# Weight pieces of a decoder-block kernel: the rows of each piece stored in memory in another order, and read back by a three-dimensional pattern

## The chip, the cores and the metric

The kernel runs on all 8 cores of one Trainium2 chip. Every core runs the same program on its own 32 of the 256 tokens, with its own copy of the inputs in device memory; the cores do not talk to each other. The metric is the device time in microseconds (us) of the slowest core.

## What the kernel computes

One decoder block, depth 1, on `x` of 1 x 256 x 2048 in float32:

- `h = rmsnorm(x)`; one combined projection `h @ w_in` gives the queries, three pairs of keys and values, branch gates, and the inputs `z`, `xbc` and `dt` of a state-space mixer and two merge gates.
- `o_nsa`: sparse attention with a compressed, a selected and a sliding-window branch, gated per head.
- `o_ssm`: Mamba-2 (a causal convolution, a chunked scan, a gated norm).
- `x = x + (sig(g_nsa) * o_nsa W_bn + sig(g_ssm) * o_ssm W_bs) W_out`.
- `x = x + PEER(rmsnorm(x))`: 8 heads choose 16 of 16,384 experts per token; an expert is a row of `peer_u` (dotted with `h`) and a row of `peer_v` (scaled and summed).
- A final rmsnorm.

Every weight is read once by each core, so that a core reads 260 MB from device memory in a run.

## The kernel before

The weights are cut on the host (`lay_out`, L1559) into **pieces** of 128 rows x 2048 float32, 1024 KB each, 8 KB a row: row p of a piece goes to partition p of the on-chip memory. `feature_tiles` (L1541) and `row_tiles` (L1546) make arrays of shape (pieces, 128, 2048), one array for each kind of weight; the kinds that are streamed this way are in `AT_KINDS` and get the prefix `w_`. There are 181 pieces: 180 full ones and one small one (`w_small`, 128 x 1280). `stream_order` (L84) writes their order out by hand: first the small one, then key, value, query and gate pieces mixed so that heavy pieces (which TensorE multiplies three times, in high and low halves) alternate with light ones, then `bn`, `bs`, `wo`, `wqa`, `wqb`.

The pieces go through a ring of `SLOTS` = 9 slots (`slot_ap`, L230). The program of SyncE (SP, L311 to L322) is short: it loads the transposed tokens `x_T` in four transfers of 512 KB, and then issues one transfer for each piece, in the order of `STREAM`. Ahead of transfer n it waits until piece n - 9 has been used up (`piece_used`, which TensorE counts up with its last matmul on a piece). Each transfer counts up the semaphore `landed` of its slot by 16, and TensorE, ScalarE and VectorE wait for that.

```
width = KT * SMALL if kind == "small" else PIECE
sp.dma_start(slot_ap(n, width), a[kind][i]).then_inc(landed[n % SLOTS], 16)
```

The destination `slot_ap(n, width)` is 128 partitions x 2048; the source `a[kind][i]` is one piece, 128 x 2048, contiguous. So both sides of the transfer count along one outer dimension of 128.

Heavy pieces are split by ScalarE (L829, high part) and VectorE (L1095, low part) and multiplied by TensorE at L351 and L368; light ones are multiplied at L392. After the last piece the experts are chosen (VectorE, L1425 to L1479), and GpSimd (POOL) fetches the 64 expert blocks into the same ring by indirect transfers (L818): 128 rows of 8 KB, each picked by its own index out of `peer_u` or `peer_v`. These two tables, the keys `sub_keys`, the tokens and the small tables are not in `AT_KINDS`.

Of the kernel before, what the change touches and what calls it, by code (L numbers as in the profile page):

```python
# [29 lines left out]
P = 128  # L30
# [31 lines left out]
SLOTS = 9  # L62
SMALL = SH + 3 * HEADS
QUARTERS, QUARTER = 4, 512
CHOICE_AT = 2
LEAD = 3
AFTER_X = 10
# [104 lines left out]
def build(nc, a):  # L172
    with ExitStack() as ctx:
# [3 lines left out]
        def sem(name):  # L177
            return ctx.enter_context(nc.semaphore(name))
# [51 lines left out]
        def slot_ap(n, width=PIECE):  # L230
            at = (n % SLOTS) * PIECE
            return ring[:, at:at + width]
# [24 lines left out]
        landed = [sem(f"landed{k}") for k in range(SLOTS)]  # L257
# [9 lines left out]
        def ev(name):  # L267

            if name not in E:
                E[name] = sem(name)  # L270
            return E[name]
# [39 lines left out]
        @block.sync  # L311
        def _(sp):
            for c in range(4):
                sp.dma_start(tok[:, c * 1024:(c + 1) * 1024], a["x_T"][c]).then_inc(x_in[c], 16)
            for n, (kind, i) in enumerate(STREAM):
                if n >= SLOTS:
                    sp.wait_ge(piece_used, n - SLOTS + 1)
                width = KT * SMALL if kind == "small" else PIECE
                sp.dma_start(slot_ap(n, width), a[kind][i]).then_inc(landed[n % SLOTS], 16)
            sp.wait_ge(ev("out_ready"), 1)  # L320
            sp.dma_start(a["out"], h2_row).then_inc(ev("stored"), 16)
            sp.wait_ge(ev("stored"), 16)  # L322
# [501 lines left out]
        def _(act):  # L824
# [203 lines left out]
            for e in range(EXPERTS):  # L1028
                if e == CHOICE_AT + 3:
                    act.wait_ge(ev("choice_in"), 2)  # L1030
# [14 lines left out]
        def _(v):  # L1045
# [376 lines left out]
            def best_keys(s):  # L1422
                v.wait_ge(ev("key_scores"), s + 1)
                v.wait_ge(ev("iota_made"), 1)
                st.apart(v.tensor_copy(sc, bank[5][:, 0:256]))  # L1425
                v.nop().then_inc(ev("key_scores_kept"), 1)
                halves = [(sc[:, c * P:(c + 1) * P], sc2[:, c * P:(c + 1) * P], sv[:, c * 16:(c + 1) * 16],
                           si[:, c * 16:(c + 1) * 16]) for c in range(2)]

                for x, y, val, at in halves:  # L1430
                    st.mark(v.max(val[:, 0:8], x))
                st.wait()
                v.nop(nofuse=True)
                for x, y, val, at in halves:
                    st.mark(v.max_index(at[:, 0:8], val[:, 0:8], x))
                    st.mark(v.match_replace(y, val[:, 0:8], x, FLOOR))
                st.wait()
                v.nop(nofuse=True)
                for x, y, val, at in halves:
                    st.mark(v.max(val[:, 8:16], y))  # L1440
                st.wait()
                v.nop(nofuse=True)
                for x, y, val, at in halves:
                    st.mark(v.max_index(at[:, 8:16], val[:, 8:16], y))

                st.wait()
                v.nop(nofuse=True)

            def best_pairs():
                st.apart(v.tensor_tensor(mat(cand), rows(sv[:, 0:16]), cols(sv[:, 16:32]), ALU.add))  # L1450
                st.mark(v.tensor_copy(sif, si))
                st.apart(v.max(best[:, 0:8], cand))
                st.mark(v.max_index(pos[:, 0:8], best[:, 0:8], cand))
                st.apart(v.match_replace(cand2, best[:, 0:8], cand, FLOOR))
                st.apart(v.max(best[:, 8:16], cand2))
                st(v.max_index(pos[:, 8:16], best[:, 8:16], cand2))
                st.mark(v.tensor_scalar(pa, pos, 4, None, ALU.logical_shift_right))
                st(v.tensor_scalar(pb, pos, 15, None, ALU.bitwise_and))
                st.mark(v.tensor_copy(paf, pa))
                st(v.tensor_copy(pbf, pb))  # L1460
# [40 lines left out]
            def pick_own(e):  # L1501

                v.wait_ge(ev("acted"), e + 1)
                if e >= 4:
                    v.wait_ge(ev("v_used"), e - 3)
                v.tensor_scalar(pick[:, (e % 4) * OWN:(e % 4 + 1) * OWN], same[:, 0:OWN], act_row[:, e:e + 1],
                                choice_gate[:, e:e + 1], ALU.mult, ALU.mult).then_inc(ev("picked"), 1)
# [3 lines left out]
            for e in range(EXPERTS):  # L1511
                u_dot(e)
                if e > 0:
                    pick_own(e - 1)
                if e == CHOICE_AT:
                    best_keys(1)
                elif e == CHOICE_AT + 1:
                    best_pairs()
                elif e == CHOICE_AT + 2:
                    experts_of(1)  # L1520
# [27 lines left out]
    return w.reshape(KT // per, per, P, -1).transpose(0, 2, 1, 3).reshape(KT // per, P, -1)  # L1548


def columns(x):
    return x.reshape(-1, P).T


def spread(x):
    return np.broadcast_to(x, (P, x.shape[-1]))


def lay_out(x, attn_norm, w_in, gate_bias, nsa_cmp_pos, nsa_cmp_w1, nsa_cmp_b1, nsa_cmp_w2, ssm_conv_w, ssm_conv_b,  # L1559
            ssm_dt_bias, ssm_a_log, ssm_d, ssm_norm, w_branch_nsa, w_branch_ssm, w_out, ffn_norm, peer_w_q,  # L1560
            peer_sub_keys, peer_u, peer_v, final_norm):

    at = np.cumsum([0, HEADS * HD, 6 * GROUPS * HD, 3 * HEADS, D, (X_T + 2 * B_T) * P, SH, 2 * D])
    q, kv, gates, z, xbc, dt, merge = (w_in[0][:, at[n]:at[n + 1]] for n in range(7))
    branch = lambda b, c: kv[:, (b * 2 + c) * GROUPS * HD:(b * 2 + c + 1) * GROUPS * HD]
    gates = gates.reshape(D, GROUPS, R, 3).transpose(0, 2, 1, 3).reshape(D, 3 * HEADS)
    cw = ssm_conv_w[0].reshape(CONV, X_T + 2 * B_T, P)
    par = np.concatenate([
        columns(attn_norm[0]), cw.transpose(2, 1, 0).reshape(P, -1), columns(ssm_conv_b[0]), nsa_cmp_b1[0].T,
        nsa_cmp_pos[0].transpose(2, 0, 1).reshape(P, 2 * CB), spread(ssm_dt_bias[0]), spread(ssm_a_log[0]),  # L1570
        spread(ssm_d[0]), nsa_cmp_w2[0].transpose(1, 0, 2).reshape(P, 2 * P)], axis=1)
    assert par.shape[1] == V_END
    shared = {
        "small": row_tiles(np.concatenate([dt, gates], axis=1), KT),
        "cmpk": feature_tiles(branch(0, 0)), "cmpv": feature_tiles(branch(0, 1)),
        "slck": feature_tiles(branch(1, 0)), "wink": feature_tiles(branch(2, 0)),
        "v": np.concatenate([row_tiles(branch(b, 1), 4) for b in (1, 2)]),
        "w1": nsa_cmp_w1[0].reshape(2, 4, 8, P, P).transpose(1, 3, 2, 0, 4).reshape(4, P, PIECE),
        "x": feature_tiles(xbc[:, 0:X_T * P]), "b": feature_tiles(xbc[:, X_T * P:(X_T + B_T) * P]),
        "c": row_tiles(xbc[:, (X_T + B_T) * P:], 4),  # L1580
        "q": row_tiles(q, 1), "z": row_tiles(z, 1), "mg0": row_tiles(merge[:, 0:D], 1), "mg1": row_tiles(merge[:, D:], 1),
        "bn": row_tiles(w_branch_nsa[0], 1), "bs": row_tiles(w_branch_ssm[0], 1), "wo": row_tiles(w_out[0], 1),
        "wqa": row_tiles(peer_w_q[0][:, 0:D // 2], 2), "wqb": row_tiles(peer_w_q[0][:, D // 2:], 2),
        "peer_u": peer_u[0],
        "peer_v": peer_v[0].reshape(-1, J, QUARTERS, P).transpose(0, 2, 1, 3).reshape(-1, D),
        "sub_keys": peer_sub_keys[0].transpose(3, 0, 1, 2).reshape(P, 2 * PH * NKEY),
        "blocks": (np.arange(J)[:, None] == np.arange(P)[None, :] // OWN).astype(np.float32),
        "row_par": np.concatenate([p.reshape(J, COLS) for p in (gate_bias[0, 0], gate_bias[0, 1], ssm_norm[0], ffn_norm[0],
                                                                final_norm)], axis=1),
    }  # L1590
    shared = {("w_" + n if n in AT_KINDS else n): np.ascontiguousarray(w) for n, w in shared.items()}
    each = []
    for core in range(CORES):
        table, key_table = core_tables(core)
        seen = np.concatenate([np.zeros((OWN_AT - core * OWN, D), np.float32), x[0][:(core + 1) * OWN]])
        each.append({"x": np.ascontiguousarray(seen.T.reshape(4, KT // 4, P, S).transpose(0, 2, 1, 3).reshape(4, P, KT // 4 * S)),
                     "given": np.pad(np.concatenate([par, table], axis=1), ((0, 0), (0, GIVEN - V_END - T_END))),
                     "key_table": key_table})
    return shared, each


AT_KINDS = {kind for kind, _ in STREAM}
# [17 lines left out]
```

## Time and profile before

| | us |
|---|---|
| median of 3 runs | 797.78 |
| lowest and highest | 797.67, 799.57 |
| the profiled execution: its time | 797.67 |
| the profiled execution: its span (core 1, the slowest) | 795.9 |
| spans of the 8 cores | 791.4 to 795.9 |

| engine | busy | share of the span |
|---|---|---|
| TensorE, matmuls (PE) | 560.8 us | 70% |
| TensorE, weight loads (PEld) | 352.8 us | 44% |
| VectorE (DVE) | 328.7 us | 41% |
| ScalarE (ACT) | 171.8 us | 22% |
| GpSimd (POOL) | 76.7 us | 10% |

The span runs from the first to the last instruction of a core; the time is 1.8 us more than that. A transfer is carried out by 16 DMA engines that work side by side; the profile counts them apart from the five compute engines, as the share of the 16 that is busy and as the gigabytes per second that they move. One record ("packet") is one row of a transfer, or the four bytes that count up its semaphore.

### The profile page before, as it was taken

How to read it: one execution, taken by the hardware profiler on the slowest of the kernel's cores; microseconds unless marked ns; L12 is line 12 of the kernel's file. 1: busy time of each engine (PE TensorE's matmuls, PEld its weight loads, DVE VectorE, ACT ScalarE, POOL GpSimd, SP SyncE). 2: the span in 40 equal slices, each digit the busy share in tenths (PEclk: the TensorE clock that was granted, in tenths of full speed). 3: DMA queues.
4: the chain of work that ended last, by engine and by line, in shares of the span. 5: the costliest groups of instructions: out<-in, count | busy, mean ns of one | idle time of the engine just before them, and what ended most of it. 6: DMA issues, size and time to landing. Idle time of an engine off the chain costs nothing.

```text
span 795.9 us, 10111 instructions; the slowest of 8 cores (791.4 to 795.9 us)
## 1 busy us (share of the span) xinstructions
PE 560.8 (70%) x4391; PEld 352.8 (44%) x4391; DVE 328.7 (41%) x513; ACT 171.8 (22%) x236; POOL 76.7 (10%) x84
## 2 busy tenths in 40 slices
PE   5799999989999999999886566565553333222334
PEld 4587877766578787787661201002211010000101
DVE  4835572435546566644450100001338533444332
ACT  3523231341434633222332000001101100000001
POOL 1200000000000000000000000000043322322330
PEclk9899999999999999999996855556655555555555
DMA  8999999999999999999999999999989999999995
GB/s 269 331 326 338 332 333 334 336 339 339 333 338 336 337 335 339 329 345 329 340 335 333 335 340 338 335 341 335 333 282 331 336 337 336 337 331 336 331 333 171
DMA packets 36684, 261.17 MB, mean 328 GB/s; under 512 B 4208, under 2 KB 4212, under 8 KB 5408
## 3 DMA queue, kind: packets, MB, share of 16 engines
q1 hardware_dynamic: 26784, 191.77, 71.6%
q0 software_dynamic: 9664, 68.21, 25.7%
q8 instruction: 35, 0.57, 0.3%
q10 hardware_dynamic: 192, 0.55, 0.2%
q14 instruction: 9, 0.07, 0.0%
HBM read 260.25 MB, written 0.26 MB: 327 GB/s over the span
## 4 chain that ended last, share of the span: by engine, by line
DMA 53%; PE 36%; DVE 6%; issue 3%; ACT 2%; POOL 0%; SPq 0%; DVEq 0%; POOLq 0%
PE bank L351 20%; DMA ring_sb<-peer_v,expert_sb 13%; DMA ring_sb<-peer_u,expert_sb 9%; PE bank L392 7%; DMA ring_sb<-w_wo 7%; DMA ring_sb<-w_x 5%; DMA ring_sb<-w_bn 3%; DMA ring_sb<-w_bs 3%; DMA ring_sb<-w_wqa 3%; DMA ring_sb<-w_wink 3%; DMA ring_sb<-w_b 3%; DMA ring_sb<-w_v 3%; PE bank L368 2%; DMA tok_sb<-x 1%; PE bank L749 1%
## 5 line engine op out<-in xcount | busy, mean ns | idle before, releaser
L1095 DVE TENSOR_TENSOR ring_lo_sb<-ring_sb,w_hi_sb 128x2048 fp32r<-128x2048 f32 x44 | 100.8, 2291 | 173.5 <-ACT w_hi_sb L829 173.2
L749 PE MATMUL bank<-ring_sb,pick_sb 128*32 128x256 f32 x496 | 60.0, 634 | 129.6 <-DMA ring_sb<-peer_v,expert_sb 129.6
L829 ACT ACTIVATE w_hi_sb<-ring_sb 128x2048 fp32r<-128x2048 f32 x44 | 84.1, 1911 | 192.5 <-DMA ring_sb<-w_x 82.8
L392 PE MATMUL bank<-ring_sb,late_sb 128*32 128x512 f32 (+1 forms) x512 | 83.5, 780 | 53.9 <-DMA ring_sb<-w_wo 17.7
L1498 DVE CUSTOM_DVE_ANT_0 ring_sb<-ring_sb,kT_sb 128x2048 f32<-128x2048 f32 x32 | 73.4, 2292 | 107.9 <-DMA ring_sb<-peer_u,expert_sb 107.6
L749 PEld LDWEIGHTS bank<-ring_sb,pick_sb 128*32 128x32 f32 x496 | 18.4, 158 | 171.1 <-DMA ring_sb<-peer_v,expert_sb 156.9
L351 PEld LDWEIGHTS bank<-h_hi_sb,w_hi_sb 128*128 128x128 f32 x576 | 71.7, 192 | 40.2 <-issue 35.8
L351 PE MATMUL bank<-h_hi_sb,w_hi_sb 128*128 128x256 f32 x576 | 78.9, 290 | 11.9 <-ACT w_hi_sb L829 11.8
L351 PE MATMUL bank<-h_lo_sb,w_hi_sb 128*128 128x256 f32 x576 | 75.7, 285 | 0.0
L351 PE MATMUL bank<-h_hi_sb,ring_lo_sb 128*128 128x256 f32 x576 | 74.9, 283 | 0.0
L351 PEld LDWEIGHTS bank<-h_lo_sb,w_hi_sb 128*128 128x128 f32 x576 | 72.5, 194 | 0.0
L351 PEld LDWEIGHTS bank<-h_hi_sb,ring_lo_sb 128*128 128x128 f32 x576 | 71.7, 192 | 0.0
L392 PEld LDWEIGHTS bank<-ring_sb,late_sb 128*32 128x32 f32 x512 | 16.2, 144 | 117.6 <-DMA ring_sb<-w_wo 41.7
L392 PE MATMUL bank<-ring_sb,h_end_sb 128*32 128x512 f32 x512 | 63.0, 599 | 0.0
L818 POOL DMA_INDIRECT ring_sb<-peer_u,expert_sb x32 | 32.1, 1003 | 208.4 <-DVE expert_sb L1473 162.1
L1034 ACT ACTIVATE act_row_sb<-dot_sb 128x1 f32<-128x1 f32 x32 | 6.4, 202 | 171.4 <-DVE dot_sb L1498 171.4
L798 POOL DMA_DIRECT2D late_sb<-row_par x1 | 0.5, 521 | 383.9 <-PE bank L351 383.9
L818 POOL DMA_INDIRECT ring_sb<-peer_v,expert_sb x31 | 29.3, 946 | 74.6 <-DVE dot_sb L1498 67.0
L1280 DVE SCALAR_TENSOR_TENSOR conv_buf_sb<-bank,given_sb,conv_buf_sb 128x255 f32<-128x255 f32 (+2 forms) x60 | 28.9, 482 | 2.1
L392 PEld LDWEIGHTS bank<-ring_sb,h_end_sb 128*32 128x32 f32 x512 | 12.9, 109 | 24.1 <-issue 22.5
L392 PE MATMUL bank<-ring_sb,qT_sb 128*32 128x512 f32 x128 | 18.4, 702 | 6.3 <-DMA ring_sb<-w_bn 6.3
L1401 DVE TENSOR_TENSOR late_sb<-bank,own_x_sb 128x512 f32<-128x512 f32 x1 | 0.7, 692 | 49.2 <-PE bank L392 49.2
(262 smaller groups left out, 491.7 us busy)
## 6 DMA issues: line engine op xcount, KB each, us to landing
ring_sb<-w_mg SPq DMA_DIRECT2D x32, 1024.0 KB, 18.2
ring_sb<-w_q SPq DMA_DIRECT2D x16, 1024.0 KB, 13.2
ring_sb<-w_z SPq DMA_DIRECT2D x16, 1024.0 KB, 19.0
ring_sb<-w_x SPq DMA_DIRECT2D x16, 1024.0 KB, 18.8
ring_sb<-w_bn SPq DMA_DIRECT2D x16, 1024.0 KB, 24.2
ring_sb<-w_bs SPq DMA_DIRECT2D x16, 1024.0 KB, 26.6
ring_sb<-w_wo SPq DMA_DIRECT2D x16, 1024.0 KB, 26.4
ring_sb<-w_v SPq DMA_DIRECT2D x8, 1024.0 KB, 22.7
```

The costliest lines, as they stand in the source:

```text
L351: mm = pe.matmul(bank[o % 2][:, 0:S], w[:, k * P:(k + 1) * P], x[:, k * S:(k + 1) * S], start=(part == 0 and k == 0), stop=(part == 2 and ...
L368: mm = pe.matmul(bank[st][:, :], x[:, kt * S + st * P:kt * S + (st + 1) * P], w[:, k * 512:(k + 1) * 512], start=(quarter == 0 and part == ...
L392: mm = pe.matmul(b[j * OWN:(j + 1) * OWN, 0:cols], lhs(kt), w[:, at:at + cols], start=(kt == 0), stop=(kt == KT - 1 and kind not in bias_r ...
L749: mm = pe.matmul(bank[h][j * OWN:(j + 1) * OWN, 0:S].rearrange("p (q c) -> p q c", q=2), pick[:, (e % 4) * OWN:(e % 4 + 1) * OWN], by_bloc ...
L798: pool.dma_start(norm_rows, a["row_par"][:, 2 * COLS:]).then_inc(ev("norms_in"), 16)
L818: pool.indirect_dma_start(slot_ap(n), None, a["peer_" + kind], bass.IndirectOffsetOnAxis(ap=expert[:, e:e + 1], axis=0))\
L829: return act.activation(out, x, ACT.Copy)
L1034: act.activation(act_row[:, e:e + 1], dot[:, e:e + 1], ACT.Gelu).then_inc(ev("acted"), 1)
L1095: v.tensor_tensor(lo_ap(n), slot_ap(n), hi_of(m).bitcast(F32), ALU.subtract).then_inc(lo_ready, 1)
L1280: ins = v.scalar_tensor_tensor(out[:, back:S], u[:, 0:S - back], w(CONV - 1 - back), out[:, back:S], ALU.mult, ALU.add)
L1401: v.tensor_tensor(x2_row, own_bank("wo")[:, :], own_x[:, :], ALU.add).then_inc(ev("x2_ready"), 1)
L1498: v.tensor_tensor_reduce(out=slot_ap(n), in0=slot_ap(n), in1=h_rep, scale=1.0, scalar=0.0, op0=ALU.mult, op1=ALU.add, accum_out=dot[:, e:e ...
```

## The change

On the host, the 128 rows of every piece are stored in another order. `neighbours` sees them as 16 groups of 8 rows and swaps the two counts: row g x 8 + r of the piece is stored at place r x 16 + g. The first rows of the 16 groups are thus stored side by side, then the 16 second ones, and so on. On the device the source of each of the 181 transfers is read by a pattern that undoes this: 16 groups (8 KB apart), in each 8 rows (128 KB apart), 2048 elements. The destination is what it was, so partition p gets the same data as before, and nothing else of the program differs: no transfer, wait, byte or instruction of another engine is added, removed or moved.

```diff
 QUARTERS, QUARTER = 4, 512
+GROUPS_OF_ROWS = 16
...
                 width = KT * SMALL if kind == "small" else PIECE
-                sp.dma_start(slot_ap(n, width), a[kind][i]).then_inc(landed[n % SLOTS], 16)
+                sp.dma_start(slot_ap(n, width), a[kind][i].rearrange("(r g) f -> g r f", g=GROUPS_OF_ROWS)).then_inc(landed[n % SLOTS], 16)
...
+def neighbours(w):
+
+    return w.reshape(w.shape[0], GROUPS_OF_ROWS, P // GROUPS_OF_ROWS, -1).transpose(0, 2, 1, 3).reshape(w.shape)
...
-    shared = {("w_" + n if n in AT_KINDS else n): np.ascontiguousarray(w) for n, w in shared.items()}
+    shared = {("w_" + n if n in AT_KINDS else n): np.ascontiguousarray(neighbours(w) if n in AT_KINDS else w)
+              for n, w in shared.items()}
```

## Rows read from the trace of the kernel before

**Rows 1.** The page's second part: the span in 40 slices of 19.9 us.

```profile
PE   5799999989999999999886566565553333222334
DMA  8999999999999999999999999999989999999995
GB/s 269 331 326 338 332 333 334 336 339 339 333 338 336 337 335 339 329 345 329 340 335 333 335 340 338 335 341 335 333 282 331 336 337 336 337 331 336 331 333 171
```

**Rows 2.** Windows of core 1: width, busy us by engine, clock, DMA share, GB/s.

```profile
6.00:11.00 5.00, 3.70 (x16) 2.50 (x16) 2.53 (x6) 2.11 (x2) 0.00 (x0) 1.00 1.00 249
32.00:134.00 102.00, 100.51 (x887) 82.65 (x883) 48.84 (x69) 29.94 (x32) 0.37 (x1) 1.00 1.00 333
134.00:343.00 209.00, 202.64 (x1445) 157.24 (x1446) 113.60 (x150) 80.91 (x100) 0.00 (x0) 0.98 1.00 336
343.00:566.00 223.00, 158.29 (x1150) 72.24 (x1148) 43.79 (x67) 31.68 (x46) 1.09 (x2) 0.74 1.00 337
578.00:580.00 2.00, 1.06 (x16) 0.18 (x9) 1.58 (x8) 0.22 (x1) 0.55 (x1) 0.50 0.73 279
582.00:787.00 205.00, 67.30 (x562) 21.31 (x562) 90.34 (x143) 12.70 (x40) 65.00 (x65) 0.51 0.98 328
786.00:788.00 2.00, 1.38 (x17) 0.40 (x12) 0.00 (x0) 0.00 (x0) 0.00 (x0) 0.50 0.15 59
```

**Rows 3.** The page's third part, queues: packets, MB, share of 16 engines' span.

```profile
q1 hardware_dynamic: 26784, 191.77, 71.6%
q0 software_dynamic: 9664, 68.21, 25.7%
```

**Rows 4.** The page's fourth part: the chain that ended last, by engine.

```profile
DMA 53%; PE 36%; DVE 6%; issue 3%; ACT 2%; POOL 0%; SPq 0%; DVEq 0%; POOLq 0%
```

**Rows 5.** Transfers issued: count, KB each, median us from issue to landing.

```profile
ring_sb<-w_q SPq DMA_DIRECT2D x16, 1024.0 KB, 13.2
ring_sb<-w_bs SPq DMA_DIRECT2D x16, 1024.0 KB, 26.6
ring_sb<-w_wo SPq DMA_DIRECT2D x16, 1024.0 KB, 26.4
tok_sb<-x SPq DMA_DIRECT2D x4, 512.0 KB, 8.8
ring_sb<-peer_u,expert_sb POOLq DMA_INDIRECT x32, 25.5
ring_sb<-peer_v,expert_sb POOLq DMA_INDIRECT x31, 25.6
```

**Rows 6.** Waits of SP's queue: line, for whom, us in total, times, longest.

```profile
SPq L319 <- PE bank L351: 215.5, 36, 9.5
SPq L319 <- PE bank L392: 194.2, 119, 8.5
```

## The prediction

> **What bounds the kernel now.** I read the windows first, then the slices, the queues, the landing times, and the chain last. From 32 to 566 us the 16 DMA engines are busy all the time (share 1.00 in three windows that lie end to end) and move 333, 336 and 337 GB/s [rows 2]. The slices show that this holds for nearly the whole span: 331 to 345 GB/s in most of the 40, with dips only at the start, at the choice of the experts (282) and at the end [rows 1]. The chain gives DMA only 53% and PE 36% [rows 4]; but PE's part of it lies where both are full: PE is busy 100.51 of 102 us and 202.64 of 209 us in the first two windows [rows 2]. So until 343 us the stream and TensorE are matched within 1 to 3%, and from 343 us on the stream alone sets the time (PE busy 158.29 of 223 us). The ring tells the same: a `w_bs` piece lands 26.6 us after its issue [rows 5], and nine slots of 1.049 MB at 337 GB/s are 28 us, so nearly the whole ring stands in the DMA queue. SP's waits at L319 are waits for slots, and are no cost of its own [rows 6].
>
> The time is therefore bytes by rate. The pieces are 180 x 1.0486 MB + 0.655 MB = 189.4 MB; at 337 GB/s that is 562 us, which with some 11 us of start is the place where the pieces do end. The gathers' 205 us (582 to 787) follow, and touch none of the changed arrays.
>
> **The change, part by part.** (a) Instructions: 181 issues before and after, the same waits; 0 us. SP has cover: it waits 215.5 + 194.2 us for slots [rows 6], so a slightly longer issue of a three-dimensional source would be hidden. If that cover were gone it would cost its own length 181 times; nothing points there, as the queue is always some 26 us deep [rows 5].
>
> (b) Bytes and packets: 8 KB rows before and after, 128 of them and 16 semaphore counts a piece. Both sides' rows stay contiguous. 0 us.
>
> (c) The order in which memory is read. The trace holds a fair test of it. The gathers fetch rows of the same 8 KB at places that the data picks, far apart and in no order; the pieces are 1 MB runs. If neighbourhood in memory paid, the pieces should go faster. By the queues' rows, one packet takes 0.716 x 16 x 795.9 us / 26784 = 340 ns of an engine on the pieces' queue and 0.257 x 16 x 795.9 / 9664 = 339 ns on the gathers' queue [rows 3]; the slices agree, 333 to 341 GB/s under pieces and 331 to 337 under full gathers [rows 1]. So going from scattered 8 KB rows to one solid megabyte brought nothing, and drawing the rows closer still inside that megabyte should bring nothing either. The best slice, 345 GB/s [rows 1], is the bound for a gain: 189.4 MB / 345 = 549 us, 13 us less than 562, of which TensorE lets through only part (it has 1.5 + 6.4 us free until 343 us [rows 2]): some 5 of 223 us after 343, and 3 of 311 before, 8 us. On the other side: a source that steps 128 KB within a group could meet the same part of memory again and again; the scattered gathers show no such penalty, and I set 0, with 249 GB/s (the slowest window in which all 16 engines are busy, 6 to 11 us [rows 2]) as the far end.
>
> The Trainium skill, "DMA: Bandwidth & Descriptors" (Latency and other measured facts), says that row pitches of large powers of two lose rate, from 2 MiB up, and 512 KiB does not. By that rule the 64 KB between the old shares was harmless, so nothing is to be won back; the trace agrees, with 340 against 339 ns [rows 3].
>
> (d) Which partitions an engine writes. This part isn't named by the edit, yet I think it decides. Before, source and destination both count 128 rows, and the rows can be dealt out to the 16 engines in any way that serves. After, the source counts 16 groups of 8, so that a share can only be one group: eight neighbouring partitions, 8g to 8g + 7, in this order. No row shows how the rows were dealt out before, nor what two engines cost each other when they write into the same part of the on-chip memory. So I bound it.
>
> Lower end 0: the way in doesn't matter. Upper end: the engines go in pairs that always use the same way in. Two rows show how fast an engine goes when the memory isn't loaded, in windows where only part of the 16 are busy: 59 / 0.15 = 393 GB/s and 279 / 0.73 = 382 GB/s for all 16 [rows 2]; I take 390. Always in step, pairs would halve that: 195 GB/s, 189.4 MB / 195 = 971 us in place of 562, +409 us. In between: if two engines share a way in during half of their rows, half of the rows take twice as long, 390 / 1.5 = 260 GB/s, 728 us, +166 us. Half is what engines that have drifted apart would do, if each share of 8 rows falls into two halves with a way in for each. The window at 6 to 11 us shows that 16 busy engines can be at 249 GB/s [rows 2], so such a rate with a DMA share of 1.00 is nothing strange. I take 260, which lies near that row.
>
> The Trainium skill says why this is more than a worry. "SBUF — State Buffer" (Door 1: The DMA port swizzle) gives partitions p and p + 32 the same of 16 ports, four neighbours to a port, at about 27 GB/s each; "DMA: Bandwidth & Descriptors" (The descriptor swizzle) says that a plain 128-partition transfer gives each engine just the eight partitions of one port. With groups of eight neighbours, engines g and g + 4 (8g and 8g + 32) would share two ports, four rows on one and four on the other: the halves of the last paragraph. By the page's port figure, an estimate, engines in random step would move 16 x 27 / 1.5 = 290 GB/s, and 653 us for the pieces. No row here can show it, as every large transfer of this kernel counts 128 rows on both sides.
>
> **Forecast.** (a) to (c) 0, (d) +166 us: 797.7 us of the profiled execution + 166 = 964 us. That execution lies within 0.1 us of the median of the runs, so no correction. TensorE's slack grows and hides under the stream; ScalarE and VectorE get each piece later and nothing else waits for them. The experts' choice and the gathers come 166 us later and take as long as now.
>
> **Rivals.**
> 1. Nothing changes (the dealing-out costs nothing, and reading order neither). For it: (c), and that the rate is the same under very different reads, so that something behind the 16 engines caps it at 337 GB/s; a cap hides a loss at the ways in until these fall below 337, that is until 390 / (1 + f) = 337, f = 16% of the rows shared. Against it: in (d) the share is 50%. Time 798 us.
> 2. Faster: closer rows ease the memory. For it: engines run at 382 to 393 GB/s where memory is not loaded and at 337 where it is [rows 2], so memory does cost them some. Against: 340 against 339 ns [rows 3]. TensorE is next in line, at 98% busy before 343 us. Time 797.7 - 8 = 790 us.
> 3. Slower by less or more than I say, by the same mechanism: shared in 30% of the rows, 390 / 1.3 = 300 GB/s, 631 us, +69, 867 us; shared in 64%, 238 GB/s, 796 us, +234, 1032 us; always in step 1207 us. Which one depends on whether the engines drift apart; they start each run in step, which speaks for the upper part.
>
> **How the numbers follow.** A measurement of this kernel tells 0.3% (2.4 us) from no change. The read side is settled by rows as nothing (0.25 for the first rival), with 0.13 left for a gain. The write side has no row that excludes a loss and a mechanism that fits the edit exactly: 0.62, with 964 us as the likeliest. Within that case I put 9 in 10 between 850 and 1030 us. The cases of both signs hold most of the chance, so the range that holds 8 in 10 runs from 790 us (the gain's value) to 1030 us; the likeliest case's own is 850 to 1030. Faster 0.13, same 0.25, slower 0.62.
>
> **What would show it.** Under the pieces the DMA share stays at 1.00 while GB/s falls to about 260 in all slices up to some 740 us; the q1 queue's time per packet grows from 340 to some 440 ns, the q0 queue's stays at 339. `w_bs` and `w_wo` land in nine slots' worth, 9.44 MB / 260 = 36 us, in place of 26.5. The gathers keep 331 to 337 GB/s and 205 us. The chain's DMA share rises, PE's falls, and TensorE's clock falls below 1.00 where it is now at 1.00 only if its gaps grow. Rival 1 shows as 337 GB/s and 340 ns as before; rival 2 as 340 to 345 GB/s with PE at 100% before 343 us. I'm wrong if q1's packets stay at 340 ns, or if q0's grow as well, which would put the cause into something that both share.

## The result: 1000.07 us in place of 798.53

The median of 12 runs of the changed kernel is 1000.07 us (978.16 to 1022.99); the kernel before, measured beside it, has 798.53 us over 12 runs. The ratio is 1.2346, 95% interval 1.2278 to 1.2414. (Every ratio with an interval is of the runs counted as fast, of which the changed kernel has only two, 978.94 and 992.35 us, since its cores differ by 7% or more in every run; so times are compared here by the medians of all runs, and theirs have the ratio 1000.07 / 798.53 = 1.252.) The profiled execution took 1020.56 us, at the upper end of these runs. No instruction more was executed: 10111, as before, and the packets are the same in number and bytes.

The page of the profile after, core 3, the slowest: PE, DMA share and GB/s in 40 slices of 25.5 us, then the two big queues, then the chain by engine.

```profile
PE   4986778787788985986666574344454343333334
DMA  9999999999999999999999999999999999999996
GB/s 234 229 232 232 232 245 268 264 257 260 261 244 242 238 240 246 243 237 235 234 231 228 239 229 229 231 234 235 234 233 234 254 317 337 335 336 334 333 338 240
...
q1 hardware_dynamic: 26784, 191.77, 79.7%
q0 software_dynamic: 9664, 68.21, 20.1%
...
DMA 74%; PE 16%; DVE 3%; issue 2%; ACT 2%; POOL 1%; POOLq 0%; SPq 0%; DVEq 0%
```

Against [rows 1] the second line is unchanged and the third is another: the 16 engines are as busy as ever, and under the pieces they move 228 to 268 GB/s instead of 326 to 345. Only where the gathers begin, in slice 33, does the rate rise (317) and come back to 333 to 338. The queues say the same by packet. q1: 0.797 x 16 x 1018.7 us / 26784 = 485 ns against 340; q0: 0.201 x 16 x 1018.7 / 9664 = 339 ns, as in [rows 3]. So what got slower is the transfer that was edited, and nothing that it shares with the gathers. The chain's DMA part grew from 53% [rows 4] to 74%, PE's fell from 36% to 16%.

The same in windows (columns as in [rows 2]), core 3: all pieces, the gathers, and a middle stretch.

```profile
2.00:812.00 810.00, 544.41 (x3793) 364.01 (x3793) 236.32 (x362) 156.19 (x191) 14.03 (x16) 0.79 1.02 241
812.00:1010.00 198.00, 65.13 (x546) 20.97 (x546) 88.96 (x143) 12.70 (x40) 65.98 (x61) 0.50 0.99 332
343.00:566.00 223.00, 168.09 (x1212) 133.81 (x1211) 84.51 (x116) 58.10 (x72) 0.57 (x2) 0.89 1.02 237
```

Core 1 of the same execution, all pieces; and a stretch of 100 us on core 0, all of it pieces too:

```profile
2.00:700.00 698.00, 525.43 (x3808) 353.30 (x3809) 234.97 (x361) 156.53 (x191) 14.91 (x16) 0.82 1.02 280
...
200.00:300.00 100.00, 93.02 (x560) 67.71 (x559) 47.67 (x55) 32.66 (x42) 0.00 (x0) 0.97 1.01 337
```

The cores run the same program and part company: 241 GB/s on core 3, 280 on core 1, and the spans go with it. Core 0 even has the rate of before, 337 GB/s, for 100 us: the edited transfer is not slow at all times.

```profile
core 0: 909.7 us, clock 0.749
core 1: 906.2 us, clock 0.752
core 2: 1012.5 us, clock 0.728
core 3: 1018.7 us, clock 0.732
core 4: 976.7 us, clock 0.738
core 5: 935.3 us, clock 0.755
core 6: 971.0 us, clock 0.740
core 7: 967.4 us, clock 0.738
```

Before, the eight lay within 4.5 us of each other; now it is 112.5 us. From run to run it is not always the same core that is last.

Landing times (columns as in [rows 5]) and SP's wait for slots, core 3:

```profile
ring_sb<-w_q SPq DMA_DIRECT2D x16, 1024.0 KB, 30.9
ring_sb<-w_bs SPq DMA_DIRECT2D x16, 1024.0 KB, 39.4
ring_sb<-peer_u,expert_sb POOLq DMA_INDIRECT x32, 25.4
...
SPq L320 <- PE bank L352: 316.9, 36, 13.6
```

A `w_bs` piece lands after 39.4 us (26.6 before), which is nine slots of 1.0486 MB at 241 GB/s = 39.2 us: the whole ring is queued. The `w_q` pieces show where TensorE's part of the bound went: they landed after 13.2 us when TensorE held the ring back, and now after 30.9, as the stream does. SP still waits for slots, longer than in [rows 6], so the three-dimensional source costs SP nothing that anyone sees.

### The profile page after: what moved, and what is told of

It is laid out like the page before. It is cut to its first block, busy times and chain, and to the rows that moved or that the text cites. A ratio compares the mean times of both kernels' runs of the same rounds, so it can differ in the third digit from the quotient of the medians.

```text
span 1018.7 us, 10111 instructions; the slowest of 8 cores (906.2 to 1018.7 us)
## 1 busy us (share of the span) xinstructions
PE 613.1 (60%) x4391; PEld 386.9 (38%) x4391; DVE 328.1 (32%) x513; ACT 170.8 (17%) x236; POOL 81.1 (8%) x84
## 3 DMA queue, kind: packets, MB, share of 16 engines
q1 hardware_dynamic: 26784, 191.77, 79.7%
q0 software_dynamic: 9664, 68.21, 20.1%
## 4 chain that ended last, share of the span: by engine, by line
DMA 74%; PE 16%; DVE 3%; issue 2%; ACT 2%; POOL 1%; POOLq 0%; SPq 0%; DVEq 0%
DMA ring_sb<-w_x 12%; PE bank L352 8%; DMA ring_sb<-w_wo 8%; DMA ring_sb<-peer_v,expert_sb 7%; DMA ring_sb<-w_v 7%; DMA ring_sb<-peer_u,expert_sb 5%; DMA ring_sb<-w_wqb 5%; DMA ring_sb<-w_bn 4%; DMA ring_sb<-w_bs 4%; DMA ring_sb<-w_wqa 4%; DMA ring_sb<-w_cmpv 4%; DMA ring_sb<-w_b 4%; PE bank L393 4%; DMA ring_sb<-w_wink 3%; DMA ring_sb<-w_slck 3%; DMA ring_sb<-w_w 3%
## 5 line engine op out<-in xcount | busy, mean ns | idle before, releaser
L393 PE MATMUL bank<-ring_sb,late_sb 128*32 128x512 f32 (+1 forms) x512 | 91.4, 839 | 115.4 <-DMA ring_sb<-w_wo 37.2
L352 PE MATMUL bank<-h_hi_sb,w_hi_sb 128*128 128x256 f32 x576 | 100.1, 341 | 92.3 <-ACT w_hi_sb L830 85.9
L352 PEld LDWEIGHTS bank<-h_hi_sb,w_hi_sb 128*128 128x128 f32 x576 | 92.2, 244 | 122.8 <-issue 115.1
L352 PE MATMUL bank<-h_lo_sb,w_hi_sb 128*128 128x256 f32 x576 | 81.5, 299 | 0.0
L352 PEld LDWEIGHTS bank<-h_lo_sb,w_hi_sb 128*128 128x128 f32 x576 | 79.4, 211 | 0.0
L393 PE MATMUL bank<-ring_sb,h_end_sb 128*32 128x512 f32 x512 | 65.3, 619 | 0.0
L819 POOL DMA_INDIRECT ring_sb<-peer_v,expert_sb x31 | 34.0, 1096 | 78.3 <-DVE dot_sb L1499 62.1
L369 PE MATMUL bank<-w_hi_sb,h_hi_sb 128*128 128x512 f32 x64 | 21.5, 490 | 19.4 <-ACT w_hi_sb L830 14.4
L369 PEld LDWEIGHTS bank<-w_hi_sb,h_hi_sb 128*128 128x128 f32 x64 | 14.2, 233 | 29.6 <-ACT w_hi_sb L830 26.6
## 6 DMA issues: line engine op xcount, KB each, us to landing
ring_sb<-w_q SPq DMA_DIRECT2D x16, 1024.0 KB, 30.9
ring_sb<-w_bs SPq DMA_DIRECT2D x16, 1024.0 KB, 39.4
```

Of the source, the lines that this page charges most:

```text
L352: mm = pe.matmul(bank[o % 2][:, 0:S], w[:, k * P:(k + 1) * P], x[:, k * S:(k + 1) * S], start=(part == 0 and k == 0), stop=(part == 2 and ...
L369: mm = pe.matmul(bank[st][:, :], x[:, kt * S + st * P:kt * S + (st + 1) * P], w[:, k * 512:(k + 1) * 512], start=(quarter == 0 and part == ...
L393: mm = pe.matmul(b[j * OWN:(j + 1) * OWN, 0:cols], lhs(kt), w[:, at:at + cols], start=(kt == 0), stop=(kt == KT - 1 and kind not in bias_r ...
L819: pool.indirect_dma_start(slot_ap(n), None, a["peer_" + kind], bass.IndirectOffsetOnAxis(ap=expert[:, e:e + 1], axis=0))\
```

## The experiments

The theory, called W in the expectations: a share of the transfer, that is the rows that one of the 16 DMA engines carries, is now eight neighbouring partitions, and engines meet in pairs where they write. No trace names the engine of a row, so the runs can bear out the theory only by the rates of the forms. Its rivals: R, the reading order or pitch costs; D, a three-dimensional source costs as such. Times of the full kernels are compared with the kernel before on the same chip: 786.86 us (21 runs) for the first four, 791.0 us (23 runs) for the last three.

### The same layout with 32 groups

```diff
-GROUPS_OF_ROWS = 16
+GROUPS_OF_ROWS = 32
```

> The changed kernel with 32 groups of 4 rows in place of 16 groups of 8: rows still stored by turns (pitch within a group 256 KB), source still three-dimensional, but a share of eight rows can now be two groups that don't lie side by side in the on-chip memory. Theory W (engines in pairs write into the same part of the on-chip memory because each share is eight neighbouring partitions): the loss goes, 797 to 800 us, q1's time per packet 340 ns. Theory R (the reading order or the large pitch costs): 950 us or more, time per packet some 430 ns. Theory D (a three-dimensional source costs as such): the same as the changed kernel, some 1000 us. Side question, whether nearer reads are worth anything once the dealing-out is as before: if yes 790 us, if the queue's rows of before were a fair test 798 us.

Measured: 785.24 us (11 runs), ratio 0.9981, interval 0.9972 to 0.9990. One constant takes the whole loss away. The source is still three-dimensional, the rows are still stored by turns, and the pitch inside a group has doubled, to 256 KB. That alone ends D; and it leaves of R only an order that would cost with 16 groups and not with 32, which the next kernel rules out. Its windows, core 0 (columns as in [rows 2]):

```profile
32.00:134.00 102.00, 99.66 (x875) 81.87 (x875) 48.08 (x69) 29.87 (x30) 0.00 (x0) 1.00 1.00 340
134.00:343.00 209.00, 202.88 (x1464) 156.17 (x1463) 117.21 (x154) 80.89 (x100) 0.00 (x0) 0.99 0.99 340
343.00:560.00 217.00, 157.05 (x1170) 72.64 (x1162) 41.76 (x73) 32.23 (x46) 1.09 (x2) 0.75 1.00 339
```

### The dealing-out alone, and its control

The host keeps the rows in the old order and puts a gap of one row behind each group, so that the pattern of groups cannot fold into one dimension.

```diff
-sp.dma_start(slot_ap(n, width), a[kind][i]).then_inc(landed[n % SLOTS], 16)
+sp.dma_start(slot_ap(n, width), a[kind][i][:, 0:P // GROUPS_OF_ROWS, :]).then_inc(landed[n % SLOTS], 16)
...
+def with_gaps(w):
+
+    w = w.reshape(w.shape[0], GROUPS_OF_ROWS, P // GROUPS_OF_ROWS, -1)
+    return np.concatenate([w, w[:, :, 0:1]], axis=2)
```

With 16 groups:

> The dealing-out alone: rows stored in the old order, with a gap of one row behind each group of 8, read as 16 groups of 8 neighbouring rows. No row is moved nearer to another's. Theory W: all of the loss, 975 to 1025 us, GB/s under the pieces 230 to 300. Theory R: 798 us. Theory D: some 1000 us.

Measured: 1001.8 us (5 runs, 963.2 to 1024.68). No row was read in another order, and all of the loss is there. The page's GB/s, slowest core:

```profile
GB/s 242 229 230 232 230 233 234 233 231 231 231 230 239 236 241 239 238 237 239 258 257 248 238 242 234 234 234 238 237 238 238 255 275 357 334 344 424 421 421 266
```

The last full slices of this row, under gathers, are worth a look: 424, 421 and 421 GB/s. This is core 5 (span 1000.0 us), and core 4 ends at 908.5 us. In the same run core 7 rises as core 6 ends (871.7 us). In the changed kernel core 4 (976.7 us) rises as core 5 ends (935.3 us); core 3 (1018.7 us) stays at 347 GB/s or below, as core 2 ends at 1012.5 us, though the six others have ended by 976.7. (This takes the cores as started together.) Windows of gaps16 core 5 and core 7, then of the changed kernel's cores 4 and 3:

```profile
912.00:975.00 63.00, 23.54 (x196) 7.17 (x192) 31.43 (x37) 2.43 (x12) 23.95 (x26) 0.50 1.01 421
875.00:970.00 95.00, 36.75 (x304) 11.29 (x304) 47.40 (x58) 5.37 (x21) 34.01 (x36) 0.50 1.01 420
940.00:965.00 25.00, 9.82 (x88) 2.99 (x80) 12.87 (x16) 2.36 (x7) 8.67 (x8) 0.50 1.01 420
980.00:1008.00 28.00, 9.67 (x80) 2.98 (x80) 10.90 (x16) 2.50 (x7) 8.19 (x7) 0.50 0.99 347
```

So what holds a core at some 338 GB/s here is its neighbour (cores 0 and 1, 2 and 3, 4 and 5, 6 and 7), and not all eight. Together the two reach about 2 x 338 = 676 GB/s; two cores that both fetch slow pieces at 240 stay far below that.

With 32 groups:

> The same with gaps behind groups of 4 rows (32 groups), old order of the rows: the control for the gaps. Theory W: 797 to 801 us. Theory R: 798 us. Theory D: some 1000 us. If the gaps themselves cost anything, it shows here.

Measured: 786.02 us (10 runs), ratio 0.9994, interval 0.9985 to 1.0004. Gaps and the third dimension cost nothing.

### Two transfers of 64 rows for each piece

The kernel before, with nothing of the change in it:

```diff
-sp.dma_start(slot_ap(n, width), a[kind][i]).then_inc(landed[n % SLOTS], 16)
+for half in range(2):
+    rows = slice(half * P // 2, (half + 1) * P // 2)
+    sp.dma_start(slot_ap(n, width)[rows, :], a[kind][i][rows, :]).then_inc(landed[n % SLOTS], 16)
```

(and the waits for `landed` count 32 a piece.)

> The kernel before, with each piece fetched by two transfers of 64 rows (partitions 0 to 63, 64 to 127) in place of one of 128; memory order, rows and source pattern (two-dimensional, contiguous) are as before. Theory W says that the way in, not the source's form, is what counts: the sixteen engines work on one half of the on-chip memory's partitions at a time and meet there in pairs unless they have drifted apart, 900 to 1030 us, GB/s 230 to 300 under the pieces. Theories R and D: 798 us, or a few us more for 181 further issues that SP's waits hide.

Measured: 969.34 us (5 runs), ratio 1.2267, interval 1.2214 to 1.2320. GB/s, slowest core:

```profile
GB/s 228 226 226 228 233 241 246 243 242 239 245 247 245 280 294 333 333 209 227 231 241 243 245 248 249 247 250 250 249 248 251 254 304 338 344 339 385 421 421 279
```

Nearly the same loss with a plain, two-dimensional, contiguous source. What this kernel has in common with the slow ones above is, by the theory, which partitions the 16 engines write at one time. A rival of this run's own is that a transfer of 64 rows costs more for its shortness. But the rate even climbs to 333 for two slices (of 24 us) and falls to 209 again, in one and the same program, so transfers this short can run at the full rate, and the loss depends on something that changes as the stream runs. The last slices rise as the neighbour core ends, here too: core 7's to 421 as core 6 ends (890.7 us), and core 1's to 422 as core 0 does (886.7 us).

### Transfers alone, memory not loaded and loaded

A kernel that leaves the whole block out and only moves 1 MB pieces into nine slots, in stages that start from idle engines.

> No computation of the block: one core alone, nothing but transfers of 1 MB into nine slots, in stages that each start with all engines idle: 32 plain ones, 96 of the change's form, 32 with gaps behind groups of 8, 32 in 32 groups of 4, 32 pairs of 64 rows, then 10 plain ones and 10 of the change's form, each issued when the one before has landed. Memory is not loaded here. Theory W: plain some 390 to 425 GB/s, 32 groups the same; the change's form and the gapped form start near half of that, some 215 GB/s, and rise as the engines drift apart; pairs of 64 rows like the change's form; one at a time, a transfer of the change's form takes nearly twice as long as a plain one (some 5 us against 3 us plus what both have in common). Theory R (a matter of loaded memory): all forms alike. Theory D: all three-dimensional forms slow, 32 groups too.

One core; windows inside the first five stages: plain; the change's form; gaps behind groups of 8; 32 groups; pairs of 64 rows (columns: width, POOL busy, clock, DMA share, GB/s):

```profile
10.00:60.00 50.00, 0.00 (x0) 1.00 1.01 423
120.00:480.00 360.00, 0.00 (x0) 1.00 1.01 222
580.00:640.00 60.00, 0.00 (x0) 1.00 1.01 226
720.00:750.00 30.00, 0.00 (x0) 1.00 1.01 422
800.00:880.00 80.00, 0.00 (x0) 1.00 1.02 218
```

The two last stages, one transfer at a time, plain and then the change's form:

```profile
935.00:985.00 50.00, 0.00 (x0) 1.00 0.62 209
990.00:1050.00 60.00, 0.00 (x0) 1.00 0.64 148
```

Plain and 32 groups 423 and 422, the other three 218 to 226: within 7% of half, with nothing else on the chip. One at a time, a transfer takes 1.0486 MB / 209 = 5.0 us in plain form and 1.0486 / 148 = 7.1 us in the change's; that is 1.4 times as long and not nearly twice, but the difference of 2.1 us is what the two stream rates make of a megabyte (4.7 us at 222 GB/s, 2.5 at 423). In one more point the expectation missed: the rate did not rise over the 360 us window. By the theory, the engines did not drift apart with memory unloaded.

> The same stages on all eight cores at once, again with nothing of the block computed. Theory W: plain 335 to 350 GB/s, 32 groups the same, the change's form 220 to 300 and different from core to core, the gapped form and the pairs of 64 rows like it. Theory R: change's form slow, gapped form as fast as plain. One at a time as on one core.

All eight cores at once; core 0 (same five forms), and the change's form on cores 1 and 4:

```profile
10.00:70.00 60.00, 0.00 (x0) 1.00 0.99 338
120.00:520.00 400.00, 0.00 (x0) 1.00 1.02 218
610.00:670.00 60.00, 0.00 (x0) 1.00 1.01 233
730.00:790.00 60.00, 0.00 (x0) 1.00 0.98 341
840.00:920.00 80.00, 0.00 (x0) 1.00 1.02 220
...
120.00:520.00 400.00, 0.00 (x0) 1.00 1.02 229
...
120.00:520.00 400.00, 0.00 (x0) 1.00 1.01 217
```

Plain transfers fall from 423 to 338 GB/s when all cores read, as in the kernel; the change's form stays where it was, at 217 to 229 on all cores. So 338 is a bound of memory that two cores share, and 218 a bound of something else: two cores at 229 ask for 458 of 676 GB/s. The expectation missed here: it had 220 to 300 GB/s and clear differences between cores. Eight cores that fetch nothing but the change's form stay together near half of the rate; the higher and unlike rates of the full kernel need something else besides.

### Do the engines' places against each other set the rate?

Two more kernels of transfers alone tried to set engines four apart half a share apart, by small transfers that were meant for the first 12, 8 or 4 engines alone.

> Nothing but transfers again, all eight cores, in the change's form, each stage from idle engines: (1) 64 of them; (2) three small transfers ahead, of 4 rows for each of the first 12, the first 8 and the first 4 engines, so that engines 4 apart are 4 rows apart, then 64; (3) 32 plain ones and directly behind them 64; (4) the small one for the first 4 engines alone, then 32. Theory W with phases that persist: (1) some 217 GB/s to the end of the stage, as in the run before; (2) 330 GB/s or more, as plain ones; (3) in between, 230 to 320, different from core to core, because loaded memory has moved the engines apart at random under the plain ones; (4) 217, because half of the pairs are still in step and the ring waits for them. If the phase is without effect, or is lost within some transfers: all four alike.

> The same on one core, memory not loaded: (1) 222 GB/s; (2) 400 GB/s or more; (3) near 222, as nothing has moved the engines apart under the plain ones; (4) 222. If the phase is without effect, all four 222.

On one core, stage 2 ran at 229 GB/s against 219 in stage 1, stages 3 and 4 at 226 and 228; I had expected 400 or more in stage 2. On eight cores stage 2 gave 221 to 275, where I had expected 330 or more. The small ones did not do what I had meant, and the runs do not say why. A third kernel put them into the running stream:

> One core alone, nothing but transfers, memory not loaded; the change's form throughout but for the last 32. Stage 1: 72 transfers. Stage 2: 8, then a transfer of one row each for the first 12 engines, all into 12 neighbouring partitions, and one for the first 4 engines into 4 neighbouring ones, then 64. By theory W four engines that write into four neighbouring partitions take turns, so that each of these two delays its engines by four rows' time, and engines 4 apart end up half a share apart. Stage 3: 8, then only the small one for the first 4 engines, then 64. Stage 4: 32 plain ones. Theory W with phases that persist: stage 1 222 GB/s; stage 2 222 up to the small ones and then 380 to 422, as plain; stage 3 222 throughout, as half of the pairs are still in step; stage 4 422. If the phase is not what decides (or the small transfers don't set it): 220 to 240 in stages 1 to 3.

Measured in the four stages (after the small ones in 2 and 3):

```profile
20.00:300.00 280.00, 0.00 (x0) 1.00 1.01 219
400.00:640.00 240.00, 0.00 (x0) 1.00 1.01 234
740.00:970.00 230.00, 0.00 (x0) 1.00 1.01 228
1020.00:1070.00 50.00, 0.00 (x0) 1.00 1.01 422
```

Again 7% and no more. The trace tells how far the engines did come apart: each transfer's semaphore is counted up 16 times, which I read as once by each engine, and the time from the first to the last of these counts is their spread. In stage 1 the median spread is 0.24 us, in stage 2 it is 0.91 us, where half a share at the slow rate would be 4 rows x 16 x 8192 B / 219 GB/s = 2.4 us. So the test did not set the condition that it was to test, and says little either way.

Stage 3 of the eight-core kernel says more: 32 plain transfers, and directly behind them 64 of the change's form. By the theory, loaded memory moves the engines apart by chance under the plain ones, on each core differently (in the plain stages of the two kernels before, the median spread is 0.5 us on one core and 1.1 to 2.2 us on eight). In the 200 us behind them each core keeps a level of its own (windows 700 to 900 us, GB/s, and the median spread of the landing counts in them):

```
core     0     1     2     3     4     5     6     7
spread   2.1   3.4   2.0   3.6   1.0   3.1   1.9   4.7  us
rate     228   264   243   274   218   235   227   316  GB/s
```

Cores 4 and 7 in the profile's rows:

```profile
700.00:900.00 200.00, 0.00 (x0) 1.00 1.02 218
...
700.00:900.00 200.00, 0.00 (x0) 1.00 0.99 316
```

The core whose engines stayed together has 218, the one whose engines came furthest apart 316, and between them the order is nearly kept. It is what the theory expected, and it is a correlation over eight cores, not an intervention. Nor is the spread the quantity that sets the rate. In stage 2 of the same run the median spreads are 2.5 to 4.4 us, and core 3 has 221 GB/s with 4.4 us, where in stage 3 it has 274 with 3.6. Stage 2 on one core has 229 GB/s with 4.5 us, and core 3 of the changed kernel 237 with 7.5 us (343 to 566 us). By the theory what counts is how far the two engines of a pair are apart, and the 16 counts don't say which engine is whose. That the engines' places set the rate is therefore not shown.

The full kernel with the three small transfers ahead of the first piece:

> The changed kernel with the three small transfers of the phase test (4 rows for each of the first 12, 8 and 4 engines, 0.8 MB in all) ahead of the first piece, so that engines which write into the same part start half a share apart. Theory W with phases that persist under loaded memory: the loss is mostly gone at first (330 GB/s in the first slices) and comes back as far as the engines drift, 800 to 900 us. If the phase is soon lost: some 960 to 1000 us.

Measured: 932.63 us (5 runs, 903.82 to 950.62), against 791.0 of before on the same chip: ratio 1.18. Less than the change's 1.25 (both of medians, on two chips), more than the 800 to 900 us that I had expected, with 238 to 288 GB/s in the first eight slices where I had asked for 330. It can't be told from this whether the small transfers helped by their place or by some disorder. This theory's practical side, to keep the form and mend the phase, is not shown.

### Is there anything in nearer reads?

> 64 groups of 2 rows, dealt out as before. Reading neighbours is nearer still. If the 0.2% of 32 groups comes from nearer reads: as much or more, ratio 0.996 to 0.999. If it doesn't: 0.999 to 1.001.

Measured: 791.78 us (12 runs), ratio 1.0005, interval 0.9981 to 1.0028.

> 32 groups of 4 a second time, on this chip. The gain repeats (ratio 0.997 to 0.999) or was of that chip alone (0.999 to 1.001).

Measured: 788.80 us (12 runs), ratio 0.9971, interval 0.9947 to 0.9994. With 0.9981 on the first chip, 32 groups are faster than before by 0.2 to 0.3% on both, some 2 us, and beat both kernels of this case. Why is open: its control with gaps and the old order (0.9994) lies close to it, and 64 groups, whose reads are nearer still, show no gain.

## Why the prediction was right, and where a step missed

**The bound.** That the 16 engines are full for the whole stream, and that rate alone turns into time, held in every run: DMA share 1.00 before, 1.02 after.

**(a) issues, (b) packets: 0.** Held; the control with 32 groups and gaps has the same issues and a source of three dimensions, at a ratio of 0.9994.

**(c) reading order: 0.** Held: rows by turns in 32 groups at 0.9981, the old order in 16 groups with gaps at the full loss. The queues' 340 against 339 ns were a weaker test than I took them for: both queues ran at the bound of two cores that share memory, where a small cost of scattered rows could hide. (The slices under pieces also run from 326 to 345 GB/s, not from 333 to 341.) The stronger test came with the runs: with the neighbour core done, scattered gathers run at 420 to 421 GB/s, and contiguous megabytes on one core alone at 423. On pitches the Trainium skill, "DMA: Bandwidth & Descriptors" (Latency and other measured facts), has 207 GB/s at a row pitch of 512 KiB against 214 in full, and 164 at 2 MiB. These runs agree as far as they reach: 256 KB inside the 32 groups did no harm.

**(d) the dealing-out.** The mechanism that the forecast chose is the one that the runs bear out: the three forms that by the theory give each engine eight neighbouring partitions, or all engines one half of the partitions at a time, lose, and the two others are at the old rate. The kernel with pairs of 64 rows has nothing of the change but this. That these forms lose for different reasons, the one for its count of 16 and the other for its halves, is not excluded by any run; their like rates alone (222, 226 and 218 GB/s on one core) speak against it. The ports that the Trainium skill describes in "SBUF — State Buffer" (Door 1: The DMA port swizzle) fit all five forms: there, 64 partitions reach half of the ports, and the pairs of 64 rows moved 218 GB/s unloaded. For 32 groups this needs that an engine gets two groups of one port, as in a plain transfer; that is inferred from their 422 GB/s and not seen. That the meeting place is a port is that page's account; the runs show which forms lose, not which engine wrote where, nor what lies behind it.

**The size of (d): the step that missed.** I took 390 GB/s for unloaded engines and half of the rows shared, 260 GB/s and +166 us. The slowest core of the profiled execution had 241 GB/s, so 189.4 MB / 241 = 786 us for the pieces in place of 728; that execution took 1020.56 us and the median run 1000, in place of 964. Two terms were off. The unloaded rate is 423, not 390, which speaks for a better result; I had read it from two windows of 2 us in which only part of the engines were busy. Against it, more rows were shared than half: 423 / 241 = 1.76, so 76% by my own formula, and 423 / 280 = 1.51, 51%, on core 1. I had written that engines which have drifted apart share half; the runs showed the change's form at nearly half of the unloaded rate as long as nothing else runs (222 GB/s over 360 us on one core, 217 to 229 on eight), and in the full kernel another level on each core. And the metric takes the slowest of eight such cores. What I had priced was an average core, and a mechanism with chance in it is charged at the worst of eight.

Part of the hit is luck. The median core of the profiled execution has a span of 969 us, within 1% of the forecast, but the two terms erred in opposite directions: with the unloaded rate right and half of the rows shared, 423 / 1.5 = 282 GB/s gives 672 us for the pieces and 907 us in all. The packets of q1 say the same, 485 ns where I had some 440. (The prediction's estimate of 290 GB/s is 16 x 27 / 1.5 = 288, which changes nothing.)

**The rivals.** "Nothing changes" fell: the cap of shared memory is at 338, and the form's own rate over all pieces lies below it, at 241 to 280 GB/s on the two cores shown. "Faster" fell at its root: TensorE's slack would have let 8 us through (3 before 343 us and 5 after), but nearer reads bring at most the 2 us of 32 groups. TensorE's clock, which I had named among the signs, has a mean of 0.89 under heavy pieces (window at 343 us, PE busy 168 of 223 us) where it had 0.98 before (134 to 343 us, PE busy 202.64 of 209 [rows 2]): of its two levels, 1.2 and 2.4 GHz, it had the lower one for some 22% of the window. PE waited there 48.8 us in 14 waits for the high parts of pieces, and before, 6.6 us in all.

## What to carry to other kernels

The shape of a transfer's access pattern can halve the rate with every DMA engine still shown as busy: here 16 groups of eight rows, or two transfers of 64 partitions, did (222 and 218 GB/s against 423). When a kernel is bound by transfers, read GB/s beside the DMA share, and ns per packet of each queue beside the others: here that named the guilty queue without one experiment. Try a new form in streams on one core as well as on all: bare streams on all eight cores had 217 to 229 GB/s and hid how unlike the cores are in the full kernel. And where a mechanism has chance in it and the metric is the slowest of eight cores, price the tail and not the mean.

## What the runs showed of the hardware that I had not expected

- Unloaded, two forms of the same megabyte differ by a factor of 1.87 to 1.94: 423 against 218 to 226 GB/s. The slow form held its rate for at least 360 us.
- A level that differs between cores (218 to 316 GB/s) and holds for 200 us, in transfers that follow directly on plain ones. From idle engines the same form had 216 to 230 on the eight cores.
- A core whose neighbour has finished fetches its gathers at 420 to 421 GB/s, the same as plain unloaded transfers; while the neighbour still gathers it has some 331 to 347, on core 3 of the changed kernel even when the six others were done. The 331 to 337 of the kernel before is thus the share of one of two cores, not the gathers' own limit.
